# A hybrid decoder step on eight cores: how seven of them multiply their own weights

**Profile.** How to read it: one execution, slowest core, us unless ns; L and a number is a source line. 1 busy time by engine, 2 the same in 40 slices (tenths; PEclk the granted TensorE clock), 3 DMA queues, 4 the chain that set the end, 5 groups by cost and what they waited for, 6 DMA issues and landing times.

```text
span 979.2 us, 9624 instructions; the slowest of 8 cores (857.2 to 979.2 us)
## 1 busy us (share of the span) xinstructions
PE 769.4 (79%) x3327; PEld 501.2 (51%) x3327; DVE 680.8 (70%) x671; ACT 602.4 (62%) x735; POOL 185.3 (19%) x178
## 2 busy tenths in 40 slices
PE   4999998999985777676677877777777777777775
PEld 3777776777753444354544544444444444444443
DVE  5948356444455787477788887787877777777775
ACT  5645354453456777484667876766766666666664
POOL 5970000006032476337311000000000000000000
PEclk9999999999987999777898999999989989999998
DMA  7844454455559899977799999999999999999995
GB/s 229 244 134 135 129 155 140 165 194 187 194 196 326 291 305 336 306 261 242 234 321 311 307 326 315 312 316 317 306 313 300 309 290 304 314 320 320 316 310 183
DMA packets 71064, 257.36 MB, mean 263 GB/s; under 512 B 8233, under 2 KB 8361, under 8 KB 70880
## 3 DMA queue, kind: packets, MB, share of 16 engines
q1 hardware_dynamic: 66000, 239.19, 75.9%
q0 software_dynamic: 5008, 17.49, 5.3%
HBM read 255.52 MB, written 1.17 MB: 262 GB/s over the span
## 4 chain that ended last, share of the span: by engine, by line
DMA 33%; PE 30%; DVE 16%; ACT 11%; issue 5%; POOL 3%; SPq 0%; ACTq 0%; DVEq 0%; POOLq 0%
DMA few_raw<-weights 31%; PE ps L458 21%; DVE few_w_lo L1006 12%; ACT few_w_hi L711 8%; PE ps L516 4%; PE ps L517 3%; PE ps L485 2%; DMA few_kc<-cache_k,few_index_k 2%; POOL few_ga L1418 1%; POOL few_mp L1421 1%; DMA few_x_raw<-xT 1%; DVE few_sum L1137 1%; DVE few_hid L1191 1%; ACT few_soft L856 1%; ACT few_soft L858 1%
## 5 line engine op out<-in xcount | busy, mean ns | idle before, releaser
L1006 DVE TENSOR_TENSOR few_w_lo<-few_raw,few_w_hi 128x1024 fp32r<-128x1024 f32 x444 | 558.3, 1267 | 258.7 <-ACT few_w_hi L711 254.4
L711 ACT CAST few_w_hi<-few_raw 128x1024 fp32r<-128x1024 f32 x444 | 462.0, 1046 | 305.3 <-DMA few_raw<-weights 236.7
L516 PE MATMUL ps<-few_w_hi,few_h_x 128*128 128x512 f32 x352 | 166.9, 474 | 69.1 <-DVE few_w_lo L1006 67.7
L517 PE MATMUL ps<-few_w_lo,few_h_x 128*128 128x512 f32 x352 | 151.0, 429 | 0.0
L516 PEld LDWEIGHTS ps<-few_w_hi,few_h_x 128*128 128x128 f32 x352 | 73.5, 209 | 139.1 <-DVE few_w_lo L1006 126.7
L458 PE MATMUL ps<-few_w_hi,few_xb_hi 128*128 128x512 f32 x256 | 103.1, 403 | 14.0 <-DVE few_w_lo L1006 14.0
L516 PE MATMUL ps<-few_w_hi,few_act_x 128*128 128x512 f32 x176 | 80.1, 455 | 38.9 <-DVE few_w_lo L1006 36.5
L458 PE MATMUL ps<-few_w_hi,few_xb_lo 128*128 128x512 f32 x256 | 102.2, 399 | 0.0
L458 PE MATMUL ps<-few_w_lo,few_xb_hi 128*128 128x512 f32 x256 | 102.0, 399 | 0.0
L516 PE MATMUL ps<-few_w_hi,few_xq 128*128 128x512 f32 x160 | 77.5, 484 | 9.9 <-DVE few_w_lo L1006 9.9
L517 PEld LDWEIGHTS ps<-few_w_lo,few_h_x 128*128 128x128 f32 x352 | 74.0, 210 | 11.4
(11 more groups left out here) (183 smaller groups left out, 752.6 us busy)
## 6 DMA issues: line engine op xcount, KB each, us to landing
few_raw<-weights SPq DMA_DIRECT2D x444, 512.0 KB, 5.7
few_x_raw<-xT SPq DMA_DIRECT2D x8, 516.0 KB, 8.5
few_psc<-pool_scale SPq DMA_DIRECT2D x1, 512.0 KB, 6.3
few_x_own<-x_own SPq DMA_DIRECT2D x1, 512.0 KB, 7.0
y<-few_y SPq DMA_DIRECT2D x4, 128.0 KB, 4.8
few_const<-const SPq DMA_DIRECT2D x1, 462.5 KB, 13.4
few_kc<-cache_k,few_index_k POOLq DMA_INDIRECT x16, 12.3
few_vc<-cache_v,few_index_v POOLq DMA_INDIRECT x16, 10.2
```

The source lines that it names most:

```text
L516: nc.tensor.matmul(bank(i)[0:part_rows, :], x, mem.w_hi[n % PARTS][:, k, :], start=first, stop=False)
L517: mm = nc.tensor.matmul(bank(i)[0:part_rows, :], x, mem.w_lo[n % PARTS][:, k, :], start=False, stop=last)
L711: nc.scalar.copy(mem.w_hi[n % PARTS][:, :, :], mem.raw[n % RAW][:, :, :]).then_inc(hi_made, 1)
L1006: nc.vector.tensor_tensor(mem.w_lo[n % PARTS][:, :, :], mem.raw[n % RAW][:, :, :], mem.w_hi[n % PARTS][:, :, :].bitcast(F32), ALU.subtract ...
```

**Starting point.**

| | before |
|---|---|
| time, median of 3 runs | 985.42 us (984.7 to 991.61) |
| span of the profiled execution, core 7 (slowest) | 979.2 us |
| spans of cores 1 to 6 | 953.5 to 978.7 us |
| span of core 0 | 857.2 us |
| busy, core 7: PE / DVE / ACT / POOL | 769.4 / 680.8 / 602.4 / 185.3 us |
| moved by DMA, core 7 | 257.36 MB, mean 263 GB/s |
| of it the page gathers (q0, software_dynamic) | 17.49 MB, 5.3% of the engines' span |
| L1006 split, low part, each | 1267 ns, 444 times |
| L711 split, high part, each | 1046 ns, 444 times |
| chain that ended last | DMA 33%, PE 30%, DVE 16%, ACT 11% |
| first and last matmul of sample rows with a key/value chunk (L485) | start 21.3 and 280.2 us |
| few_qblk (prompt scores), first and last matmul | 290.8 and 386.2 us |
| first and last issue of a weight chunk | 3.1 and 961.9 us |

**Computes.**

```python
def in_proj(x, norm_g, w_in, q_g, k_g):           # x: 512 prompt tokens, or 8 x 4 sample tokens; D_MODEL = 2048
    h = rms_norm(x, norm_g) @ w_in                # columns: q 1024 | k 1024 | v 1024 | u 1024 | g_attn 2048 | g_pool 2048
    ...
# mixers: stick-breaking attention (16 heads x 64) over k, v (and 16 cached pages a sample row), window means of u
a = o_attn @ w_attn_proj                          # 1024 x 2048
mixed = sigmoid(g_attn) * a + sigmoid(g_pool) * o_pool
h = x + mixed @ w_out                             # 2048 x 2048
gate, up = split(rms_norm(h, norm2_g) @ w_gate_up)   # 2048 x 11264
y = h + (silu(gate) * up) @ w_down                # 5632 x 2048
```

**Change tried.** On cores 1 to 7 own chunks are no longer split. The 64 rows are kept as plain float32, the two 128-row tiles of a chunk are multiplied with the raw weights at the same time of the program, one into rows 0 to 63 of the bank, one into rows 64 to 127, and the two halves are added where the high and low parts were. Key/value chunks are split as before, through 2 pairs of part buffers in place of 4. The landing ring has 11 slots, and 15 once keys and values are done. 80 own chunks lie beside the 32 key/value chunks, in place of 48. The 20 own chunks that remain before the attention projection are spread over 44 places of the common list, the others of which hold no chunk; attention units are 2 places apart (2.3 before). The gates of the attention come before u in the stream, and the sample rows lie ahead of the prompt rows. Core 0 keeps its splits, its 5 slots and 4 part pairs, with the new order of chunks.

```diff
-BESIDE = [1] * (2 * KV_CHUNKS) + [2] * (2 * KV_CHUNKS)
+BESIDE = [2] * (2 * KV_CHUNKS) + [3] * (2 * KV_CHUNKS)
+PAUSED = 44
...
+SPREAD = OWN_STREAM[sum(BESIDE):OWN_STREAM.index((OWN_B, B_ATTN, 0))]
+for place in range(PAUSED):
+    due = SPREAD[place * len(SPREAD) // PAUSED:(place + 1) * len(SPREAD) // PAUSED]
+    STREAM += due or [(REST, 0, 0)]
...
-ROLES = [Role("few", MANY, FEW, TOKENS, True, 2.3), Role("many", 0, MANY, P, False, 3)]
+ROLES = [Role("few", MANY, FEW, TOKENS, True, 2, 11, 2, 5), Role("many", 0, MANY, P, False, 2.5, 5, 4, 3)]
...
+    def split(s, n):
+        return STREAM[n][0] == KV or (STREAM[n][0] == OWN_B and not s.HALVES)
+
+    def ring(s):
+        s.SPLIT_AT = [n for n in range(PLACES) if s.split(n)]
+        s.SPLIT = {n: i for i, n in enumerate(s.SPLIT_AT)}
+        extra = 2 * s.PARTS if s.HALVES else 0
+        s.SLOTS = s.RAW + extra
+        holds = {slot: -1 for slot in range(s.RAW)} | {slot: KV_LAST[-1] for slot in range(s.RAW, s.SLOTS)}
...
     def load(n):
-        if n >= RAW:
-            sp.wait_ge(lo_made, n - RAW + 1)
...
+        before = s.HELD_BY[n]
+        if before >= 0 and s.HALVES:
+            sp.wait_ge(used, DONE[before])
...
     def own_chunk(n):
-        pe.wait_ge(lo_made, n + 1)
+        pe.wait_ge(*(arrived(n) if s.HALVES else (lo_made, s.SPLIT[n] + 1)))
...
-                        elif s.PAIRED:
-                            x = operand(i)[:, at, :]
-                            nc.tensor.matmul(bank(i)[0:part_rows, :], x, mem.w_hi[n % PARTS][:, k, :], start=first, stop=False)
-                            mm = nc.tensor.matmul(bank(i)[0:part_rows, :], x, mem.w_lo[n % PARTS][:, k, :], start=False,
-                                                  stop=last)
+                        elif B_U <= i < B_GATE_POOL:
+                            mm = nc.tensor.matmul(bank(i)[0:s.URO, :], mem.xq[:, at, :], raw(n)[:, k, :], start=first, stop=last)
+                        else:
+                            mm = nc.tensor.matmul(bank(i)[k * s.ROWS:(k + 1) * s.ROWS, :], operand(i)[:, at, 0:s.ROWS],
+                                                  raw(n)[:, k, :], start=j == 0, stop=kt >= BLOCK_TILES[i] - KC)
```

More of the change, by code:

```diff
@@ L84 @@
 BLOCKS = len(BLOCK_TILES)
-KV, OWN_B = "key/value", "own"
+GATES = [i for i in range(BLOCKS) if B_GATE <= i < B_U or B_GATE_POOL <= i < B_POOL]
+KV, OWN_B, REST = "key/value", "own", "rest"
 KV_STREAM = [(KV, i, j) for i in range(KV_BLOCKS) for j in range(KV_CHUNKS)]
 OWN_STREAM = [(OWN_B, i, j) for i in range(BLOCKS) for j in range(BLOCK_TILES[i] // KC)]
-BESIDE = [1] * (2 * KV_CHUNKS) + [2] * (2 * KV_CHUNKS)
+BESIDE = [2] * (2 * KV_CHUNKS) + [3] * (2 * KV_CHUNKS)
+PAUSED = 44
 STREAM = [c for n, chunk in enumerate(KV_STREAM) for c in [chunk] + OWN_STREAM[sum(BESIDE[:n]):sum(BESIDE[:n + 1])]]
-STREAM += OWN_STREAM[sum(BESIDE):]
-CHUNKS = len(STREAM)
+SPREAD = OWN_STREAM[sum(BESIDE):OWN_STREAM.index((OWN_B, B_ATTN, 0))]
+for place in range(PAUSED):
+    due = SPREAD[place * len(SPREAD) // PAUSED:(place + 1) * len(SPREAD) // PAUSED]
+    STREAM += due or [(REST, 0, 0)]
+STREAM += OWN_STREAM[OWN_STREAM.index((OWN_B, B_ATTN, 0)):]
+PLACES = len(STREAM)
+CHUNK_AT = [n for n in range(PLACES) if STREAM[n][0] != REST]
+DONE = [sum(m <= n for m in CHUNK_AT) for n in range(PLACES)]
 FIRST = [STREAM.index((OWN_B, i, 0)) for i in range(BLOCKS)]
@@ L96 @@
 KV_LAST = [STREAM.index((KV, i, KV_CHUNKS - 1)) for i in range(KV_BLOCKS)]
-RAW, PARTS, AHEAD = 5, 4, 3
+CONST_AT = 3
 pieces = lambda n: [i for i in range(KV_CHUNKS) if 8 * i // 5 == n]
-SUMS_AFTER = LAST[B_Q] - 2
+SUMS_AFTER = KV_LAST[0] - 1
+TAKEN = [max(n, KV_LAST[0] + 1) for n in LAST]
 U_TURN_AFTER = [LAST[B_U] + 2, LAST[B_U + 1] + 2]
@@ L124, with __init__ @@
 class Role:
-    def __init__(s, name, start, own, seq, paired, every):
-        s.name, s.START, s.OWN, s.SEQ, s.PAIRED = name, start, own, seq, paired
+    def __init__(s, name, start, own, seq, halves, every, raw, parts, ahead):
+        s.name, s.START, s.OWN, s.SEQ = name, start, own, seq
+        s.HALVES = halves
+        s.RAW, s.PARTS, s.AHEAD = raw, parts, ahead
         s.ROWS = s.OWN + NT
@@ L162, in __init__ @@
         s.AT_END = s.SCORE_AFTER[-1] + APPLY + 2
-        assert s.AT_END <= LAST[B_POOL + 3]
+        assert s.SCORE_AFTER[-1] < FIRST[B_POOL] and s.AT_END <= LAST[B_POOL + 3]
+        assert s.TURN_AFTER[-1] < LAST[B_U]
+        s.ring()
+    def split(s, n):
[6 more added lines that the diff above has]
+        holds = {slot: -1 for slot in range(s.RAW)} | {slot: KV_LAST[-1] for slot in range(s.RAW, s.SLOTS)}
+        s.SLOT, s.HELD_BY, s.TIMES, times = {}, {}, {}, [0] * s.SLOTS
+        for n in CHUNK_AT:
+            slot = min(holds, key=lambda k: (holds[k], k))
+            s.SLOT[n], s.HELD_BY[n] = slot, holds[slot]
+            times[slot] += 1
+            s.TIMES[n] = times[slot]
+            holds[slot] = n
     def unit_rows(s, n):
@@ L174, in u_rows @@
     def u_rows(s, u):
-        return s.QW if s.kind_of(u) == PROMPT and not s.PAIRED else P
+        return s.QW if s.kind_of(u) == PROMPT and not s.HALVES else P
     def at_step(s, n, lag):
@@ L208, in constants @@
         at = s.C_COUNT + g * s.ROWS
-        c[:, at:at + s.OWN] = 1.0 / np.minimum(w, own + 1.0)
-        c[:, at + s.OWN:at + s.ROWS] = 1.0 / w
+        c[:, at:at + NT] = 1.0 / w
+        c[:, at + NT:at + s.ROWS] = 1.0 / np.minimum(w, own + 1.0)
     of_row = own[np.minimum(r % s.QW, s.OWN - 1)]
@@ L214, in constants @@
     return c
+SAMPLE_FIRST = True
 def prompt_order(core):
@@ L243, in region @@
             return [run(at, *specs) for specs in runs]
-        both = lambda name, n: (name, [P, n, 2 * s.ROWS], F32R)
+        both = lambda name, n: (name, [P, n, s.ROWS], F32) if s.HALVES else (name, [P, n, 2 * s.ROWS], F32R)
         chunk = [P, KC, COL]
         ring = lambda name, n, dtype: [(f"{name}{i}", chunk, dtype) for i in range(n)]
-        rings, = region(ring("raw", RAW, F32) + ring("w_hi", PARTS, F32R) + ring("w_lo", PARTS, F32R))
-        self.raw, self.w_hi, self.w_lo = rings[:RAW], rings[RAW:RAW + PARTS], rings[RAW + PARTS:]
+        parts = ring("w_hi", s.PARTS, F32R) + ring("w_lo", s.PARTS, F32R)
+        rings, more = region(ring("raw", s.RAW, F32) + parts,
+                             [(f"_{i}", chunk, F32) for i in range(s.RAW)]
+                             + [(f"raw{i}", chunk, F32) for i in range(s.RAW, s.SLOTS)])
+        self.raw, self.w_hi, self.w_lo = rings[:s.RAW] + more[s.RAW:], rings[s.RAW:s.RAW + s.PARTS], rings[s.RAW + s.PARTS:]
         (self.const, self.par, self.ms, self.root, self.rstd, self.pages, self.pages_f, self.index_f,
@@ L268, in __init__ @@
[L268 to L283, removed]
+        gate = [P, D // 2] if s.HALVES else [s.ROWS, D]
+        (self.ga_in,), = region((("ga_in", gate, F32),))
+        if s.HALVES:
+            (self.gp_in,), = region((("gp_in", gate, F32),))
@@ new lines, in __init__ @@
+        x_parts = (("xb_hi", [P, KD, s.TOK], F32R), ("xb_lo", [P, KD, s.TOK], F32R))
+        if not s.HALVES:
+            (self.xb_hi, self.xb_lo), late = region(x_parts, (("hg", [P, 4, s.ROWS], F32),))
+            self.hg = late[0]
+        late = [(f"{name}{i}", [s.ROWS, COL], F32) for name in ("silu", "hid") for i in range(2)]
+        nats, u_turn, pool_x, self.sq, late = region(
+            [(f"nat{i}", [P, COL], F32) for i in range(s.NAT + 1)] + [("hsq0", [P, COL], F32), ("hsq1", [P, COL], F32)],
@@ L284, in __init__ @@
             (("u_nat", [P, PW], F32), ("u_ext", [P, PT, s.UW], F32), ("win_a", [P, PT, s.UW], F32), ("win_b", [P, PT, s.UW], F32),
              ("wT", [P, COL], F32)),
-            (both("pool_x", PT),), [(f"sq{i}", [P, KC, s.TOK], F32) for i in range(2)])
-        self.nat, self.hsq = nats[:s.NAT], nats[s.NAT:]
-        (self.kT, self.v, self.kTs, self.vs), (self.x_raw,), (self.o_x, self.mix_x, self.h_x) = region(
+            () if s.HALVES else (both("pool_x", PT),), [(f"sq{i}", [P, KC, s.TOK], F32) for i in range(2)], late)
@@ L290, in __init__ @@
+        self.u_nat, self.u_ext, self.win_a, self.win_b, self.wT = u_turn
+        self.nat, self.hsq, self.silu, self.hid = nats[:-2], nats[-2:], late[0:2], late[2:4]
+        (self.kT, self.v, self.kTs, self.vs), (self.x_raw,), after = region(
             (("kT", [P, PAIRS, s.SEQ], F32), ("v", [P, s.NB, AW], F32), ("kTs", [P, PAIRS, NT], F32),
              ("vs", [S_TILE + NT, AW], F32)),
-            (("x_raw", [P, KD, s.TOK], F32),), (both("o_x", PAIRS), both("mix_x", KD), both("h_x", KD)))
+            (("x_raw", [P, KD, s.TOK], F32),), (both("mix_x", KD), both("h_x", KD)) + (() if s.HALVES else (both("o_x", PAIRS),)))
@@ L294, in __init__ @@
+        self.mix_x, self.h_x = after[:2]
+        self.o_x, self.pool_x = (self.oT, self.pooled) if s.HALVES else (after[2], pool_x[0])
         pages = (("kc", [P, HELD * GP, AW], F32), ("vc", [P, HELD * GP, AW], F32))
@@ L413, in kept_at @@
                 return mem.y[:, cols]
```

(87 more changed lines are left out.)

271 lines of the change are left out of this document (129 added, 142 removed).

**Effect.** Run time went down by 5.9%.

The changed kernel takes 927.88 us (median of 4 runs, 925.14 to 928.89) against 985.06 us (now the median of 4 runs): a ratio of 0.9406, 95% interval 0.9356 to 0.9456. In some executions of any of these kernels the cores of a die show a lower clock and the time is longer; every ratio is taken over the other executions, and the last kernel of the experiments, which had none, is compared core by core. The profiled execution spans 926.7 us on core 7, again the slowest. Core 0, which still splits, went from 857.2 to 876.3 us and stays off the end.

A forecast was written before the change was run, and what follows sets the result against it. PE was taken to bound keys and values, transfers the rest: 314 + 523 for 321 chunks + 57 for gathers and late row loads + 9 tail is 903, plus about 10 of imperfect DMA: 913 us, range 885 to 945.

The forecast's parts named there:

- A chunk in halves costs 1.0 us: PE's price for two plain float32 matmuls of an own chunk: at most 1.1 us, taken as 1.0.
- Keys and values end near 314 us: With 80 chunks costing 80 us beside keys and values, where 48 cost 47, that stage ends near 314 us, not 281.
- Removing the splits alone brings little in the late stage: Late stage: VectorE's splits, 1.27 us, lie below a chunk's 1.63 us transfer period, so removing them alone brings little.
- what counts is how early the transfers are full: After keys and values, 38 fewer chunks, 62 us, remain to be transferred, since more are used or landed by then.
- the 29 us net: Saving from 38 fewer chunks, 62 us, remaining after keys and values, net of that stage ending at 314 instead of 281.
- Of 44 us of lost transfer time, 30 to 40 come back: Around 400 to 500 us: fifteen slots hold 24 us of transfers and PE catches up after waits, recovering 30 to 40 us.
- the hollows: Stretches with transfers not full: DMA share about 0.8 from 400 to 500 us; with those before and after, 44 us lost.
- 10 us for imperfect transfers: Allowance of about 10 us for imperfect DMA, added to the floor of 903 us.
- PE might fall to the half clock and become the limit: Late stage rival: idler PE drops to half clock, 2.0 us a chunk, about 1,015 us; held unlikely, slower given 0.05.
- Core 0 keeps its transfers: Core 0, at 857 us, keeps its transfers and stays below the slowest core's time.

The follow-up runs named there:

- the last kernel of the experiments: Changed kernel with 11 landing slots throughout, plus ScalarE and VectorE doing the splits' engine time on unrelated tiles: 947.22 us, 21 us over the same kernel without this work.

**Why the prediction was right, and where its steps were not.**

**The main cause.** Once keys and values are made, the kernel is bound by the weight transfers, and the change lets them run. An own chunk no longer passes through ScalarE (1.05 us) and VectorE (1.27 us) before its landing slot comes free, while PE pays about the same for it, 0.91 to 0.94 us in halves against 0.98. Before, what gave a slot back was VectorE's half of the split (the engine that issues the loads waited 544 us in all for it); after, it is PE. With all chunks split again (results read by nobody) and 5 slots, the kernel took 1,030 us, against 942 with 5 slots alone; about 24 of the 85 us between their ratios lie beside keys and values, the rest behind. Part of that rest is engine time: the same work on other data, with 11 slots, cost 21 us, all lost between the end of keys and values and the start of gate/up. The other part is put down to the hold on the slots: the late stage moved 310 to 312 GB/s before and 326 to 327 after, 329 with 5 slots and no splits, and stayed at 333 when the engines did that work without holding a slot.

The column halves are the condition for it. With the two tiles one after the other PE needed 1.64 us a chunk in gate/up, more than the transfer's 1.60, and 1.77 us without the one in eight that stayed in halves, and the kernel took 1,007 us, 2.9% slower than before; most of that was lost beside keys and values, where PE is the limit. The deeper ring is the second part: 5 slots cost 2.2% of the time before, 11 cost nothing that can be measured. These do not add up to the 57 us, since each was taken from the changed kernel by itself or in pairs. The new order of the chunks, the closer attention units, the 20 chunks spread over 44 places and the own rows that are no longer split themselves were never taken alone, so their share of the 57 us is open; with all of them in place, but with splits and 5 slots, the kernel was 4.9% slower than before.

**"A chunk in halves costs 1.0 us."** Estimated from four matmuls of 256 columns in four column groups, at most 1.1 us. Measured 0.91 to 0.94. The Trainium skill, "TensorEngine Tiling (Array Packing)", section "Theoretical Speedup", has up to 2x for a small dimension of at most 64; this trace agrees, 1.77 us for two full-width matmuls of 79 rows against 0.91. The u blocks at that full price, 16 chunks, were missed in the prediction: 64 x 0.92 + 16 x 1.77 = 87 us beside keys and values, where it had 80.

**"Keys and values end near 314 us."** They ended at 314.0, with some luck. The two misses met a better rest: PE was busy 100 of 100 us from 200 to 300 at a clock of 1.00, where it had been 92 at 0.97.

**"Removing the splits alone brings little in the late stage, as they lie below the period of a chunk; what counts is how early the transfers are full."** This step failed. Comparing 1.27 us with 1.63 us treats the split as a stage of a pipeline with room enough; but with 5 slots each of them was also held through it. Gate/up and down gave back 19 us, and with 5 slots and no splits the late stage ran at 329 GB/s where the kernel before had 312. The other half of the sentence failed as well: the 29 us net that the prediction drew from more chunks beside keys and values did not show. With 64 beside in place of 80 the kernel was as fast (0.943 against 0.941): keys and values ended 17 us sooner, and the attention stage, which has idle transfer time, took in the other 16 chunks. The other 16 of the 32 moved chunks were not tested. Stage by stage the 34 us that keys and values grew are repaid by 40 in the attention, but the second is no effect of the first alone.

**"Of 44 us of lost transfer time, 30 to 40 come back, as 15 slots bridge the hollows."** Against 327 GB/s the transfers lost 47 us from 320 us to the end before and 21 after (188.4 MB in 606.7 us, less 576 for the bytes and 9.6 of tail): 26 came back. This is the term that was mis-sized: the prediction allowed 10 us for imperfect transfers, it was 21. With 314.0 + 6 to the mark at 320 + 576 + 21 + 9.6 the sum gives the 926.7.

The mechanism of the step failed as well. From 320 to 450 us, in the attention, core 7's loss did not shrink: 13 us before (294 GB/s) and 20 after (276). All that came back lies behind 450 us, 34 us of loss before and about 1 after, and there it is not the slots: with 5 slots and no splits the transfers were as full from 450 to 500 us (1.00, 327 GB/s). What the deep ring gives is chunks that have already landed when the attention projection begins: projection and output took 57 to 63 us on cores 1 to 7 with it, 72 to 78 with 5 slots.

What stays between 320 and 450 us is the attention's own chain. Its longest pieces after the change (start us, duration us, what) are the gathers of cached keys:

```profile
341.26 15.88 DMA few_kc<-cache_k,few_index_k
...
377.00 9.04 DMA few_kc<-cache_k,few_index_k
...
395.20 9.22 DMA few_kc<-cache_k,few_index_k
```

PE, in order, stands behind the chain, no slot is given back, and the loads stop. PE's own waits for these gathers, in all, times, longest:

```profile
PE ps L642 <- DMA few_kc<-cache_k,few_index_k: 9.8, 3, 5.9
```

During the longest of them, from 350 to 372 us, the loads waited 16.8 us for a slot. PE waited longer still for the attention weights that ScalarE makes, 20.0 us in nine waits from 320 to 450 us.

The stretches of 10 us in which the loads stop:

```profile
350.00:360.00 10.00, 4.07 (x38) 1.49 (x37) 3.08 (x6) 2.68 (x5) 2.88 (x2) 0.77 0.80 284
360.00:370.00 10.00, 8.12 (x68) 3.14 (x64) 3.76 (x6) 5.71 (x12) 7.10 (x6) 0.89 0.67 170
...
420.00:430.00 10.00, 7.13 (x32) 2.08 (x32) 1.16 (x3) 3.99 (x5) 0.00 (x0) 0.67 0.39 113
```

The last one comes after the gathers of keys: there PE had short waits, 1.8 us for a gather of cached values and 1.7 us for VectorE, a clock of 0.67, and few chunks to use. More slots ahead of the gathers are not seen to slow them: from issue to landing the median was 8.4 us with 5 slots and 8.1 us with 11, and 12.3 us in the kernel before.

**"PE might fall to the half clock and become the limit."** It did not: the clock was 1.00 in the late stage, with PE busy 68 of 100 us.

**"Core 0 keeps its transfers."** It kept its engines' work and still grew by 19 us; no run looked for the reason. It ends 50 us before the slowest core.

**913 us, 885 to 945, faster with 0.92.** 927.9 us lies inside, 15 above the forecast, with the hollow as the reason. The total came out near because the sum from the end of keys and values on is bounded by the bytes and the transfers' rate, which the prediction had right; that the savings came from other places than it said is luck in the total.

**What to carry to other kernels.**

A preparation step that is shorter than the transfer it prepares is not free when the landing slot is held through it: look at what gives the slot back, not only at the busiest engine. With 64 stationary columns, plain float32 in two column halves cost PE here what a split into fp32r parts did, and it took two other engines out of the stream; without the halves, and with the same 80 chunks beside keys and values, the kernel was slower than with splits. Before moving work ahead of a stage, look at whether the stage behind has idle transfer time, which would have taken the same work for nothing.

**What the runs showed of the hardware.**

Two plain float32 matmuls of 128 x 64 by 128 x 512 in the two column halves took about 0.91 us together, two of 79 columns 1.77 us. On core 7 the clock was higher with the other engines quiet: in the late stage of the kernel before, VectorE busy 80 of 100 us, it was granted 0.93 of full speed; after the change, with VectorE at 7 and PE's busy time lower (68 in place of 76), 0.97 to 1.00. With the idle engine work put beside the same matmuls cores 2 to 4 had 0.82 to 0.92, against 0.98 to 1.00 without it. That the other engines' work is the cause is not shown: other cores of the kernel before had 0.91 to 1.00 in the same stretches with the same work, and core 0 after the change had 1.00 with VectorE busy 77 and PE 92 to 95 of 100 us. The weight stream reached 326 to 341 GB/s, depending on the core. VectorE and ScalarE busy with tiles in SBUF for 84 and 73 of 100 us did not slow it (333 GB/s).
